# An earlier embedding gate, two more raw buffers and rotary tables in quarters

### What is the reference?

```python
proj = x @ w_in + b_in
qa, ka, va, ga, qb, kb, vb, gb, qi, ki, wi = jnp.split(proj, SPLIT_IDX, axis=-1)
ya = chunk_relpos_attention(qa, ka, va, rel_bias)          # 8 heads, a band of 9 chunks of 64 keys
qb, kb, qi, ki = (apply_rope(t, cos, sin) for t in (qb, kb, qi, ki))
yb = indexed_sparse_attention(qb, kb, vb, qi, ki, wi, topk)  # an indexer picks 256 keys, 8 heads on one k/v head
y = jnp.concatenate([ya * silu(ga), yb * silu(gb)], -1) @ w_out
ple = sigmoid(x @ w_pg + b_pg) * (p_i @ w_ple)
return layer_norm(ALPHA * x + y + ple, ln_g, ln_b)
```

### Which lines change?

The block PG1 with PLE1 moves from behind GB1 to between K5 and V5. Before K3 two more raw slabs lie in `row`, which later holds the output's rows, and whose load moves from K0 to K3. The raw buffer of a slab is now the one that was used longest ago. From QB1 on a fifth pair of split buffers lies in x_hi and x_lo, with slabs split one step further ahead. The heads of group B come every 36/7 steps in place of 45/7. The tables are made in four parts of two tiles at steps 3, 6, 9 and 12, in place of two parts of four at 3 and 5; the first turn of a head of group A comes a step earlier.

```diff
 BLOCKS = (["K0", "V0", "QI0", "QA0", "GA0", "K1", "V1", "K2", "V2", "GA1", "K3", "V3", "QA1",
-           "K4", "V4", "PG0", "PLE0", "K5", "V5", "GB0", "K6", "V6", "QB0", "K7", "V7", "QB1", "GB1",
-           "PG1", "PLE1", "PG2", "PLE2", "PG3", "PLE3"]
+           "K4", "V4", "PG0", "PLE0", "K5", "PG1", "PLE1", "V5", "GB0", "K6", "V6", "QB0", "K7", "V7", "QB1", "GB1",
+           "PG2", "PLE2", "PG3", "PLE3"]
...
-RAW_SLOT = [n % RAW for n in range(LATE_SLAB)]
-for _n in range(LATE_SLAB, N_SLABS):
-    _m = (_n - LATE_SLAB) % (RAW + SPARE)
-    RAW_SLOT.append((LATE_SLAB + _m) % RAW if _m < RAW else _m)
+ROW_SLAB = FIRST_SLAB["K3"]
+RAW_SLOT, RAW_PREVIOUS, _users = [], [], {}
+for _n in range(N_SLABS):
+    _slots = list(range(RAW)) + ([RAW, RAW + 1] if _n < ROW_SLAB else [])
+    if _n >= LATE_SLAB:
+        _slots += range(RAW + 2, RAW + 2 + SPARE)
+    _slot = min(_slots, key=lambda i: (_users.get(i, LATE_SLAB - 1 if i >= RAW + 2 else i - RAW - 2), i))
+    RAW_SLOT.append(_slot)
+    RAW_PREVIOUS.append(_users.get(_slot))
+    _users[_slot] = _n
...
-B_PERIOD = 45, 7
+B_PERIOD = 36, 7
...
-                       (first + 4 + late, ("turn", n, 0)), (first + 5 + late, ("turn", n, 1))]
+                       (first + 4, ("turn", n, 0)), (first + 5 + late, ("turn", n, 1))]
...
-PLE_AT, TABLE_AT = 2, {3: 0, 5: 1}
+PLE_AT, TABLE_AT, TABLE_TILES = 2, {3: 0, 6: 1, 9: 2, 12: 3}, 2
...
     def slab_parts(n):
 
+        if n >= LATE_SLAB:
+            n = LATE_SLAB + (n - LATE_SLAB) % (SPLIT + 1)
+            if n == LATE_SLAB + SPLIT:
+                at = slice(OWN - SLAB, OWN)
+                return x_hi[:, at], x_lo[:, at]
...
-            return min(n + 1 + LEAD, N_SLABS)
+            return min(n + 1 + LEAD + (n >= LATE_SLAB), N_SLABS)
...
-                pool.dma_start(row[:], io["x_own"]).then_inc(x_own_in, 16)
...
+                if b == "K3" and s == (1, 0):
+                    for n in range(ROW_SLAB):
+                        if RAW_SLOT[n] >= RAW and RAW_SLOT[n] not in RAW_SLOT[n + 1:ROW_SLAB]:
+                            wait_lo(pool, n)
+                    pool.dma_start(row[:], io["x_own"]).then_inc(x_own_in, 16)
```

More of the change, by code:

```diff
@@ L381, in build_program @@
     const_in, pos_in, p_in = sem("const_in"), sem("pos_in"), sem("p_in")
-    raw_in = [sem(f"raw_in{i}") for i in range(RAW + SPARE)]
+    raw_in = [sem(f"raw_in{i}") for i in range(RAW + 2 + SPARE)]
     head_in, head_ok, first_half = sem("head_in"), sem("head_ok"), sem("first_half")
@@ L421, in raw_of @@
             return raw[:, slot, :]
+        if slot < RAW + 2:
+            return row[:, (slot - RAW) * SLAB:(slot - RAW + 1) * SLAB]
+        slot -= 2
         at = (slot - RAW) % 2 * X_COLS + B_AT["slabs"] + (slot - RAW) // 2 * SLAB
@@ L464, in wait_slot @@
                 wait_used(eng, FIRST_ITEMS - (2 if n == FIRST_ITEMS + SPLIT - 1 else 3))
+        elif n < LATE_SLAB + SPLIT:
+            wait_used(eng, n - SPLIT)
+        elif n == LATE_SLAB + SPLIT:
+            eng.wait_ge(proj_done, DONE_AT["V7"])
         else:
-            wait_used(eng, n - SPLIT)
+            wait_used(eng, n - SPLIT - 1)
     def lead(step):
@@ L542, in slab @@
             def slab(n):
-                if n >= LATE_SLAB + RAW + SPARE:
-                    wait_lo(sp, n - RAW - SPARE)
-                elif n >= LATE_SLAB + RAW:
+                if RAW_PREVIOUS[n] is not None:
+                    wait_lo(sp, RAW_PREVIOUS[n])
+                elif RAW_SLOT[n] >= RAW + 2:
                     sp.wait_ge(proj_done, DONE_AT["V7"])
-                elif n >= RAW:
-                    wait_lo(sp, n - RAW)
                 if n == 1:
@@ L879, in _ @@
                         act.wait_ge(arg_ok, n + 1)
-                        at = tab[:, :, 4 * n:4 * n + 4, :]
+                        at = tab[:, :, TABLE_TILES * n:TABLE_TILES * (n + 1), :]
                         nc.scalar.activation(at, at, ACT.Sin).then_inc(tab_ok, 1)
@@ L1014, in table @@
                     ch.link(nc.vector.tensor_copy(pos[:], pos_i[:]))
-                tiles = slice(4 * n, 4 * n + 4)
-                each = [P, 4, FREQS]
+                tiles = slice(TABLE_TILES * n, TABLE_TILES * (n + 1))
+                each = [P, TABLE_TILES, FREQS]
                 ch.link(nc.vector.tensor_tensor(ang[:, tiles, :], freq[:].unsqueeze(1).broadcast_to(each),
```

### What did one profiled run look like?

How to read it: one execution, slowest core, us unless ns; L and a number is a source line. 1 busy time by engine, 2 the same in 40 slices (tenths; PEclk the granted TensorE clock), 3 DMA queues, 4 the chain that set the end, 5 groups by cost and what they waited for, 6 DMA issues and landing times.

```text
span 585.4 us, 8621 instructions; the slowest of 8 cores (577.0 to 585.4 us)
## 1 busy us (share of the span) xinstructions
PE 558.7 (95%) x3340; PEld 510.0 (87%) x3340; DVE 430.6 (74%) x631; ACT 275.8 (47%) x392; POOL 108.6 (19%) x80
## 2 busy tenths in 40 slices
PE   7989999899999999999999999999999999999993
PEld 6889999677899989989989989989988778888873
DVE  4595683787434777775877877777369889999997
ACT  4545322576432244244244244153257667686771
POOL 2000530003333007007006007008303300100000
PEclk9999999989999999999999999999999999999998
DMA  7748784898421238239239428337139999899921
GB/s 207 213 138 257 227 175 172 259 287 249 138 74 36 100 81 282 97 93 276 92 100 278 118 75 288 97 98 262 64 118 315 282 376 319 274 331 323 290 104 72
DMA packets 32584, 111.74 MB, mean 191 GB/s; under 512 B 3888, under 2 KB 6336, under 8 KB 32160
## 3 DMA queue, kind: packets, MB, share of 16 engines
q1 hardware_dynamic: 30240, 102.32, 55.6%
q0 software_dynamic: 2304, 8.88, 5.7%
HBM read 110.13 MB, written 1.05 MB: 190 GB/s over the span
## 4 chain that ended last, share of the span: by engine, by line
PE 71%; DVE 14%; DMA 7%; issue 3%; ACT 3%; POOL 1%; SPq 0%; DVEq 0%; ACTq 0%
PE banks L639 64%; DVE slab_lo L1001 5%; PE banks L753 3%; DMA raw<-in_x_t 3%; DMA raw<-in_w_slabs 2%; PE banks L834 2%; DMA bias_row<-in_b_rows 2%; ACT slab_hi L854 1%; DVE prob_t L1007 1%; PE banks L835 1%; ACT prob_t L860 1%; DVE y_prob L1254 1%; DVE x_lo L1001 1%; ACT banks L893 1%; DVE banks L1123 0%
## 5 line engine op out<-in xcount | busy, mean ns | idle before, releaser
L854 ACT CAST slab_hi<-raw 128x1024 fp32r<-128x1024 f32 (+2 forms) x163 | 151.4, 943 | 88.6 <-PE banks L639 54.9
L1001 DVE TENSOR_TENSOR slab_lo<-raw,slab_hi 128x1024 fp32r<-128x1024 f32 (+2 forms) x131 | 136.5, 1059 | 30.5 <-ACT slab_hi L854 15.7
L639 PE MATMUL banks<-slab_hi,x_hi 128*128 128x512 f32 (+3 forms) x360 | 137.0, 381 | 4.4 <-DVE slab_lo L1001 3.3
L639 PE MATMUL banks<-slab_hi,x_lo 128*128 128x512 f32 (+3 forms) x360 | 133.3, 370 | 0.0
L639 PE MATMUL banks<-slab_lo,x_hi 128*128 128x512 f32 (+3 forms) x360 | 132.7, 369 | 0.0
L608 POOL TENSOR_TENSOR slab_lo<-raw,slab_hi 128x1024 fp32r<-128x1024 f32 x32 | 76.7, 2419 | 255.5 <-ACT slab_hi L854 255.5
L639 PE MATMUL banks<-x_hi,slab_hi 128*128 128x384 f32 (+1 forms) x512 | 120.8, 312 | 0.1
L639 PE MATMUL banks<-x_hi,slab_lo 128*128 128x384 f32 (+1 forms) x512 | 119.3, 309 | 0.0
L639 PE MATMUL banks<-x_lo,slab_hi 128*128 128x384 f32 (+1 forms) x512 | 119.2, 309 | 0.0
L639 PEld LDWEIGHTS banks<-slab_hi,x_hi 128*128 128x128 f32 x360 | 68.1, 189 | 15.8 <-DVE slab_lo L1001 4.8
L639 PEld LDWEIGHTS banks<-x_hi,slab_hi 128*128 128x128 f32 x512 | 79.9, 188 | 1.2 <-POOL slab_lo L608 0.4
(11 more groups left out here) (185 smaller groups left out, 587.5 us busy)
## 6 DMA issues: line engine op xcount, KB each, us to landing
raw<-in_w_slabs SPq DMA_DIRECT2D x132, 512.0 KB, 5.5
x_home<-in_w_slabs SPq DMA_DIRECT2D x40, 512.0 KB, 9.2
raw<-in_x_t SPq DMA_DIRECT2D x15, 512.0 KB, 5.4
bias_row<-in_b_rows POOLq DMA_DIRECT2D x13, 256.0 KB, 5.9
raw<-in_w_first SPq DMA_DIRECT2D x16, 164.0 KB, 4.7
row<-in_x_own POOLq DMA_DIRECT2D x1, 1024.0 KB, 14.9
toeplitz<-in_toep POOLq DMA_DIRECT2D x8, 128.0 KB, 4.9
kv_b<-in_ln_g POOLq DMA_DIRECT2D x1, 1024.0 KB, 12.3
```

The source lines that it names most:

```text
L639: last = nc.tensor.matmul(o, ll if p == 2 else lh, rl if p == 1 else rh, start=first and p == 0 and opens, stop=final and p == 2 and closes)
L854: last = nc.scalar.copy(h, raw_of(n)[:, at])
L1001: last = nc.vector.tensor_tensor(l, raw_of(n)[:, at], f(h), ALU.subtract)
```

### What were the times without the change?

| | |
|---|---|
| time, median of 3 | 586.5 us (586.0 to 587.96) |
| span of the profiled execution, slowest core | 585.4 us |
| span of the fastest core in it | 577.0 us |
| TensorE busy | 558.7 us (95%) |
| VectorE busy | 430.6 us (74%) |
| ScalarE busy | 275.8 us (47%) |
| GpSimd busy | 108.6 us (19%) |
| DMA, mean over the span | 191 GB/s |

### What was predicted before the run?

The prediction took TensorE to bound the kernel nearly everywhere, busy 558.7 of 585.4 us. Gains of 3.5 (raw buffers), 1 (tables), 0.5 (row load) and 0.5 us (move) summed to 5.5 us: 581 us, range 575.5 to 586.

### What happened to the run time?

Change in run time: +1.5%.

The changed kernel took 595.19 us (median of 4 runs, 594.94 to 596.65) against 587.06 us before in the same session (586.0 to 587.96): ratio 1.0146, 95% interval 1.0124 to 1.0167, slower by 1.5%. A ratio compares only the runs in which no die was slowed, so it can differ a little from the quotient of two medians, which take in all runs.

What follows compares the result with a forecast made beforehand.

Steps and rivals of the forecast that it cites:

- The head period shrinks from 45/7 to 36/7 slabs, which packs the heads as tightly against fewer slabs as before: Late stage, group B heads: the shorter period was to keep the heads' packing unchanged; no separate time was given.
- half a microsecond of net gain for the move: PG1 with PLE1 moved behind K5: at most 1 us gained late, about 0.5 us lost in the new block.
- The way to a slower time that the prediction named: Group B heads: each stalls TensorE by 1 us or more, ending at 590 us; slower by over 0.3% had chance 0.11.
- Its other half: Behind K5: PG1 starts to wait for DVE, busy 9.65 of 10 us in 330:340; no separate size.
- The fifth pair of split buffers: Late stage: with fewer bytes competing, it was to give the move's gain of 1 us at most.
- PG1 with PLE1 costs 12.3 us wherever it stands: Moved block of nine slabs: about 12.3 us of TensorE in either place, about 0.5 us lost in the new one.
- Two more raw buffers: Start, before K3: two more slabs in store give 3.4 us of lead against 4.4 us of loss, 3.5 us gained.
- Tables in quarters: DVE's table work spread between the splits of x: 1 us gained of TensorE's 4.3 us wait for x_lo.
- the later load of the output's rows: Start: this load leaves the crowded start, 0.5 us gained.
- The early gain as a whole: Start: 3.5 us from raw buffers, 1 us from tables in quarters and 0.5 us from the output rows' load.

### Why was the prediction wrong?

The prediction was 581 us, 5.5 us faster than before; the kernel took 595.19 us, 8.1 us more than the 587.06 us before.

The main cause of the slower time is the period of the heads of group B, 36/7 steps in place of 45/7 (a step is the six products of one weight slab), together with a place in the order for each head's product of probabilities and values that stood only two steps behind the second transpose ("turn") of the head's probabilities. TensorE then waited for the turned probabilities six times, 10.5 us in all, and its granted clock fell to 0.83 in 460:480. With this product alone put one step later, everything else of the change kept, the kernel took 582.1 us. With the block PG1 moved back and the period kept at 36/7 it took 594.36 us, with the period at 45/7 as well 583.87 us. With the block moved back, the period at 45/7 and the product a step later it took 584.0 us, so neither the period nor the step costs the time by itself. A smaller cause came on top: with four pairs of split buffers and the old lead to the end in place of the fifth pair, the changed kernel took 591.96 us, about 3 us less.

Point by point:

- "The head period shrinks from 45/7 to 36/7 slabs, which packs the heads as tightly against fewer slabs as before", with half a microsecond of net gain for the move: this is the step that failed. It compared busy time against room. Room there was: VectorE was busy 91% of 480:520 before and 77% after. It left out the length of a chain inside the order. With a head every 6.4 steps the next head's exp fell at or behind the second turn; with one every 5.1 steps it comes just ahead of the cast of the turned probabilities on ScalarE, and a slab's cast and the cast of the previous head's output y follow. The path from turn to product was 3.8 us long at head 11, and two slabs cover 2.75 us. The period alone, set back to 45/7 with the block in its old place, was worth 10.5 us (594.36 to 583.87 us).
- The way to a slower time that the prediction named was in the main this one: the chain of a head through ScalarE and VectorE is no longer hidden, each head stalls TensorE by 1 us or more, 590 us. The mechanism was right, and a slower time was given a chance of 0.11. From head 8's product to head 15's the kernel lost 11.4 us, 6.8 us of it as five waits of 0.9 to 2.3 us and most of the rest as lower clock, which the 590 us left out. Its other half did not come: behind K5 TensorE waited 1.8 us for GpSimd's part of a slab and not for VectorE, which was busy 6.64 us of 330:340.
- The fifth pair of split buffers was counted as part of a gain of 1 us. Under the tight order it and the deeper lead cost about 3 us. TensorE's wait at head 8's product was 2.3 to 4.8 us over the eight cores with them and 1.5 us on every core without them.
- That PG1 with PLE1 costs 12.3 us wherever it stands was nearly right. Between the casts of K5 and K6, where it now stands, the time grew by 13.1 to 15.4 us over the eight cores (on core 7 from 43.0 to 56.6 us), so the new place cost 0.8 to 3.1 us more than the products; 0.5 us had been counted.
- Two more raw buffers were to give 3.5 us. The changed kernel with the later product took 582.1 us with them and 585.49 us without them, ratios to before 0.9936 and 0.9983: 2.8 us by the ratios and 3.4 us by the times. The mechanism was right: TensorE's idle time in 110:120 fell from 2.95 us before to 1.15 us after, and the clock in 120:130 rose from 0.86 to 1.00.
- Tables in quarters were to give 1 us. TensorE's waits for the low part of x (x_lo) in the first 70 us went from 4.2 us before to 2.8 us after in the mean of the eight cores. That fits, but no run isolated the tables, so it is not shown. The 0.5 us for the later load of the output's rows wasn't isolated either.
- The early gain as a whole was 6.6 us on the slowest core and 4.1 us in the median up to the cast of K7 (the keys of head 7 of group A), near the 5 us counted. Less of it reached the end even without the moved block: with block and period put back, the kernel took 583.87 us, a ratio of 0.9953 or 2.8 us. Its wait at head 8's product, 1.9 to 5.3 us over the cores against 1.3 to 1.7 us before, took a part.

### What carries over to other kernels?

When stages of several heads are woven into a fixed order, room on the engines is not enough. Check each pair of producer and consumer for what its in-order engines will be doing in between when the period changes, because a stage that was behind may now be ahead. When the engines are less busy and the time is longer, look for a chain, and try the consumer one step later: here that one step was worth 13 us at the tight period, and nothing at the old one.

A short stall of TensorE costs more than itself if the clock falls after it, so a stall estimate without the clock is a lower bound.

### What did the runs show of the hardware?

Behind the stall of 3.69 us from 463.4 to 467.1 us (the longest in the kernel after) the granted clock was 0.50, then 0.66, then full again:

```profile
467.00:470.00 3.00, 2.94 (x14) 2.94 (x15) 3.00 (x5) 0.95 (x2) 0.00 (x0) 0.50 1.09 362
470.00:475.00 5.00, 5.00 (x19) 4.12 (x20) 1.05 (x3) 0.27 (x1) 0.00 (x0) 0.66 0.96 229
475.00:480.00 5.00, 5.00 (x30) 4.18 (x29) 3.57 (x5) 4.14 (x6) 0.00 (x0) 1.00 1.00 293
```

A stall of the same length is not always followed by a fall. In the kernel after, the wait of 2.25 us ahead of 535.57 us was followed by 1.00 in 535:540; with the block moved back and the period kept at 36/7, the wait of 2.25 us ahead of 518.78 us was followed by 0.86 in 520:540.

The products tell the two levels apart. In the kernel after, products of head scores start 0.43 us apart from 498.52 us on, and slab products of the same shape 0.24 us apart from 500.95 us on:

```profile
498.52 0.63 PE L661 MATMUL banks<-x_lo,x_hi 128*128 128x512 f32 x1
498.95 0.63 PE L661 MATMUL banks<-x_hi,x_lo 128*128 128x512 f32 x1
...
500.95 0.40 PE L661 MATMUL banks<-slab_lo,x_hi 128*128 128x512 f32 x1
501.19 0.40 PE L661 MATMUL banks<-slab_hi,x_lo 128*128 128x512 f32 x1
```

The granted clock was 0.57 in 497:501, and 1.00 in 501:505:

```profile
497.00:501.00 4.00, 4.00 (x16) 3.36 (x16) 2.34 (x3) 0.27 (x1) 0.00 (x0) 0.57 0.89 245
```

So the rate is near half or full, and the fractions of the clock over longer stretches can be read as mixtures of the two. The Trainium skill, TensorE: Matmul & The Clock Gate, section What's actually happening, gives the same two levels, 1.2 and 2.4 GHz, with the lower one as the default that activity lifts. The trace agrees on the ratio of the two levels, by 0.43 against 0.23 to 0.24 us for products of the same shape.

In the profiled executions the cores drew together up to K7. Before, its cast began between 406.9 and 414.75 us across the cores; after, between 416.67 and 420.47 us, a spread of 3.8 us in place of 7.9 us. It did not last: the spans of the cores were 8.4 us apart before and 8.0 us after, and the metric counts the slowest core.
